# Recurrence of a hybrid layer: values and SA, keys, and y's two score matrices stacked in the rows of one product

### What is the reference?

```python
def step(S, inp):
    r_t, lw_t, k_t, v_t, kk_t, a_t = inp
    sa = jnp.einsum('bhij,bhj->bhi', S, -kk_t)
    S = (S * jnp.exp(lw_t)[:, :, None, :]
         + sa[..., None] * (kk_t * a_t)[:, :, None, :]
         + v_t[..., None] * k_t[:, :, None, :])
    y = jnp.einsum('bhij,bhj->bhi', S, r_t)
    return S, y
```

### What does the change do?

Values and SA are stored in one buffer VS, a chunk's values in its own half of the rows and its SA in the other half; both keys by tokens go into BS in the same way, and y's two masked score matrices into YM. The state's update and y's last product then contract over 128 rows at once. `from_values` and the second half of `from_tokens` fall away. To bring the pieces to their rows, the outputs of G and SA, and the keys of B0, go to the other chunk's half (`across`) for every head, and the copies and masks are split by halves of the rows. The sample step at the end is changed alike.

```diff
-        tok = [sb(f"tok{p}", [128, 3, 512]) for p in range(2)]
-        LB = [sb(f"LB{p}", [128, 8, 2, CH]) for p in range(2)]
-        MK = sb("MK", [128, 8, 2, CH])
+        VS = [sb(f"VS{p}", [128, 2, 512]) for p in range(2)]
+        BS = [sb(f"BS{p}", [128, 2, 512]) for p in range(2)]
+        L0 = sb("L0", [128, 8, CH])
+        MK = sb("MK", [128, 8, CH])
+        YM = [sb(f"YM{p}", [128, 2, 8, CH]) for p in range(2)]
...
-        def spot(h, c):
-
-            return chunk(c ^ (h % 2))
+        def across(c):
+
+            return chunk(1 - c)
 
         def out_g(h, c):
-            return P_EO[spot(h, c), c, 64 * (h // 2):64 * (h // 2) + 64]
-
-        def row_of(x, rows, h, c):
-            return x[rows, 256 * c + 64 * (h // 2):256 * c + 64 * (h // 2) + 64]
+            return P_EO[across(c), h % 2, 64 * (h // 2):64 * (h // 2) + 64]
+
+        def all_g(rows):
+            return P_EO[rows, :, 0:256].rearrange("p e (m v) -> p e m v", m=4)
...
-            def from_values(b, c):
+            def solve_head(b, c, h):
+
+                return eng.matmul(out_g(h, c), XTF[b % 2][across(c), h, :], G[across(c), 64 * h:64 * h + 64],
+                                  start=False, stop=(h == 7), skip_group_check=True)
+
+            def solve(b, c):
+
+                eng.wait_ge(ev("g_kept"), 2 * b + c + 1)
+                for h in range(8):
+                    ins = solve_head(b, c, h)
+                ins.then_inc(ev("sa_made"), 1)
+
+            def to_state(b, c):
 
                 p = b % 2
                 if b or c:
                     eng.wait_ge(ev("st_kept"), 2 * b + c)
                 if c == 0:
                     eng.wait_ge(ev("scored"), before(b, 7) + levels(b) + 1)
-                for h in range(8):
-                    eng.matmul(out_st(half(h), h), tok[p][chunk(c), 2, 64 * h:64 * h + 64], tok[p][chunk(c), 0, 64 * h:64 * h + 64],
-                               start=(h < 2), stop=False, skip_group_check=True)
-
-            def solve_head(b, c, h):
-
-                return eng.matmul(out_g(h, c), XTF[b % 2][spot(h, c), h, :], row_of(G, spot(h, c), h, c),
-                                  start=False, stop=(h == 7), skip_group_check=True)
-
-            def solve(b, c):
-
-                eng.wait_ge(ev("g_kept"), 2 * b + c + 1)
-                for h in range(8):
-                    ins = solve_head(b, c, h)
-                ins.then_inc(ev("sa_made"), 1)
-
-            def to_state(b, c):
-
-                p = b % 2
                 eng.wait_ge(ev("sa_kept"), 2 * b + c + 1)
                 for h in range(8):
-                    ins = eng.matmul(out_st(half(h), h), tok[p][spot(h, c), 1, 64 * h:64 * h + 64], row_of(SA, spot(h, c), h, c),
-                                     start=False, stop=(h >= 6), skip_group_check=True)
+                    ins = eng.matmul(out_st(half(h), h), BS[p][:, c, 64 * h:64 * h + 64], VS[p][:, c, 64 * h:64 * h + 64],
+                                     start=(h < 2), stop=(h >= 6), skip_group_check=True)
                 ins.then_inc(ev("st_made"), 1)
...
-                        ins = eng.matmul(out_y(chunk(c), h), LB[p][spot(h, c), h, 1, :], row_of(SA, spot(h, c), h, c),
+                        ins = eng.matmul(out_y(chunk(c), h), YM[p][:, c, h, :], VS[p][:, c, 64 * h:64 * h + 64],
...
-                rows = spot(h, c) if kind == RK_B0 else chunk(c)
+                rows = across(c) if kind == RK_B0 else chunk(c)
...
-                        ins = eng.matmul(P_C[chunk(c), o:o + 64], LB[f % 2][chunk(c), h, 0, :], X[chunk(c), h, :],
+                        ins = eng.matmul(P_C[chunk(c), o:o + 64], L0[chunk(c), h, :], X[chunk(c), h, :],
...
-            def from_tokens(f, y):
+            def from_tokens(f):
 
                 p = f % 2
                 if f:
                     eng.wait_ge(ev("sa_kept"), 2 * f)
                     eng.wait_ge(ev("y_centred"), f)
-                if y:
-                    eng.wait_ge(ev("g_begun"), f + 1)
                 for h in range(8):
                     for c in range(2):
-                        ins = eng.matmul(out_y(chunk(c), h) if y else out_g(h, c), MK[chunk(c), h, y, :], tok[p][chunk(c), 0, 64 * h:64 * h + 64],
-                                         start=(y == 0 and h < 2), stop=False, skip_group_check=True)
-                ins.then_inc(ev("tokens_made" if y else "g_begun"), 1)
+                        ins = eng.matmul(out_g(h, c), MK[chunk(c), h, :], VS[p][chunk(c), c, 64 * h:64 * h + 64],
+                                         start=(h < 2), stop=False, skip_group_check=True)
+                ins.then_inc(ev("tokens_made"), 1)
...
                     from_state(b, 0)
-                    from_values(b, 0)
...
-                        from_tokens(f, 0)
+                        from_tokens(f)
...
                 turn_kd(f)
                 if f == TAIL:
-                    from_tokens(f, 0)
-                from_tokens(f, 1)
+                    from_tokens(f)
...
             def keep_g(b, c):
 
                 eng.wait_ge(ev("as_made"), 2 * b + c + 1)
-                eng.copy(heads(G, 2)[:, c, :], P_EO[:, c, 0:256]).then_inc(ev("g_kept"), 1)
+                eng.copy(by_parity(G[across(c), :]), all_g(across(c))).then_inc(ev("g_kept"), 1)
 
             def keep_sa(b, c):
 
                 eng.wait_ge(ev("sa_made"), 2 * b + c + 1)
                 if c == 0 and b:
                     eng.wait_ge(ev("yo_made"), b)
-                eng.copy(heads(SA, 2)[:, c, :], P_EO[:, c, 0:256]).then_inc(ev("sa_kept"), 1)
+                eng.copy(by_parity(VS[b % 2][across(c), c, :]), all_g(across(c))).then_inc(ev("sa_kept"), 1)
 
             def keep_tok(f, n):
 
                 eng.wait_ge(ev("tok_made"), 3 * f + n + 1)
                 if n == 0 and f >= 2:
                     eng.wait_ge(ev("mixed"), f - 1)
-                eng.copy(tok[f % 2][:, n, :], (P_A, P_B, P_C)[n][:, :]).then_inc(ev("tok_kept"), 1)
+                for c in range(2):
+                    rows = across(c) if n == 1 else chunk(c)
+                    ins = eng.copy((VS, BS, BS)[n][f % 2][rows, c, :], (P_A, P_B, P_C)[n][rows, :])
+                ins.then_inc(ev("tok_kept"), 1)
...
                 bank = (P_D, P_A, P_B, P_C)[n]
-                out = (LB[f % 2], MK)[n // 2][:, :, :, :].rearrange("p (m e) a b -> p e m (a b)", e=2)[:, n % 2, :, :]
-                mask = const[:, (C_PAIR if f < TAIL else C_PAIR_DEC) - 1, :].unsqueeze(1).to_broadcast([128, 4, 128])
-                eng.tensor_tensor(out, heads(bank[:, :], 4), mask, ALU.mult).then_inc(ev("product_kept"), 1)
+                kind = (C_PAIR if f < TAIL else C_PAIR_DEC) - 1
+                step(eng.tensor_tensor(every_other((L0, MK)[n // 2], n % 2), heads(bank[:, :], 4)[:, :, 0:CH],
+                                       const[:, kind, 0:CH].unsqueeze(1).to_broadcast([128, 4, CH]), ALU.mult))
+                for c in range(2):
+                    rows = (across(c), chunk(c))[n // 2]
+                    ins = eng.tensor_tensor(every_other(YM[f % 2][rows, c, :, :], n % 2), heads(bank[rows, :], 4)[:, :, CH:2 * CH],
+                                            const[rows, kind, CH:2 * CH].unsqueeze(1).to_broadcast([CH, 4, CH]), ALU.mult)
+                ins.then_inc(ev("product_kept"), 1)
...
-                step(eng.tensor_tensor(heads(vb[:, :], 8), heads(tok[p][:, 0, :], 8), by_head(bonus[:, b, :]), ALU.mult))
+                for c in range(2):
+                    step(eng.tensor_tensor(heads(vb[chunk(c), :], 8), heads(VS[p][chunk(c), c, :], 8), bonus[chunk(c), b, :].unsqueeze(2).to_broadcast([CH, 8, RW_N]), ALU.mult))
```

More of the change, by code:

```diff
@@ L967, in recur @@
         G = sb("G", [128, 512])
-        SA = sb("SA", [128, 512])
         sq = sb("sq", [128, 512])
@@ L979, in recur @@
         srow = sb("srow", [128, 4, 512])
-        STd = sb("STd", [128, NSEQ // 2, 4, 2, RW_N])
+        STd = rkf[(TAIL - 1) % 3].rearrange("p c s w -> p (c s w)")[:, 0:NSEQ // 2 * 8 * RW_N].rearrange("p (q m s v) -> p q m s v", q=NSEQ // 2, m=4, s=2)
         sumd = X.rearrange("p (s m) v -> p s m v", s=2)
@@ L1064, in load_rk @@
                     eng.dma_start(rkf[f % 3][:, c, 0:RK_B0, :], rk3[:, c, 0:RK_B0, k:k + 128]).then_inc(ev(f"rk_in{f % 3}"), 16)
-                eng.dma_start(rkf[f % 3][half(0), :, RK_B0, :], rk3[half(0), :, RK_B0, k:k + 128]).then_inc(ev(f"rk_in{f % 3}"), 16)
                 for c in range(2):
-                    eng.dma_start(rkf[f % 3][half(1), :, RK_B0, spot(1, c)], rk3[half(1), :, RK_B0, k + CH * c:k + CH * c + CH]).then_inc(ev(f"rk_in{f % 3}"), 16)
+                    eng.dma_start(rkf[f % 3][:, :, RK_B0, across(c)], rk3[:, :, RK_B0, k + CH * c:k + CH * c + CH]).then_inc(ev(f"rk_in{f % 3}"), 16)
             def load_hk(f):
@@ L1222, in to_state @@
                 p = b % 2
+                if b or c:
+                    eng.wait_ge(ev("st_kept"), 2 * b + c)
+                if c == 0:
+                    eng.wait_ge(ev("scored"), before(b, 7) + levels(b) + 1)
```

(34 more changed lines are left out.)

### What did one profiled run look like?

The page is one execution under the profiler, slowest core; times in us unless marked ns, Lnnn a source line. Parts: engine busy times, 40 slices in busy tenths (PEclk is TensorE's granted clock), DMA queues, the critical chain, the costliest instruction groups (busy, mean ns, idle before and its releaser), DMA issues. The chain is left out here.

```text
span 3033.1 us, 82931 instructions
## 1 busy us (share of the span) xinstructions
PE 2806.8 (93%) x34821; PEld 1652.2 (54%) x34822; DVE 1405.8 (46%) x3460; ACT 843.7 (28%) x1846; POOL 335.8 (11%) x571
## 2 busy tenths in 40 slices
PE   6988999999999969999999699958999999999988
PEld 2432445455454547777777455534555555555543
DVE  3246365655566636676667445452222222222218
ACT  2357243343344413333333122110000000000005
POOL 0000000000000000000001000002222222222223
PEclk8999999999999989999999799978999999999999
DMA  8641123223242297555662685553897678778758
GB/s 293 214 142 46 67 93 130 80 95 115 92 151 91 92 250 182 143 142 158 173 163 85 206 290 217 219 222 132 301 336 269 219 286 299 283 260 301 281 201 342
DMA packets 373523, 580.75 MB, mean 191 GB/s; under 512 B 48110, under 2 KB 236838, under 8 KB 370248
## 3 DMA queue, kind: packets, MB, share of 16 engines
q1 hardware_dynamic: 318056, 483.56, 46.7%
q0 software_dynamic: 18832, 70.53, 6.6%
q10 hardware_dynamic: 36432, 23.70, 2.7%
HBM read 412.09 MB, written 165.60 MB: 190 GB/s over the span
## 5 line engine op out<-in xcount | busy, mean ns | idle before, releaser
L476 PE MATMUL pj_P<-pj_hT,pj_wc 128*128 128x448 f32 (+2 forms) x1600 | 592.3, 518 | 0.9 <-ACT pj_stage L609 0.9
L2651 PE MATMUL moe_PG<-wgu,moe_xT 128*32 128x256 f32 x9600 | 550.2, 381 | 0.0
L476 PEld LDWEIGHTS pj_P<-pj_hT,pj_wc 128*128 128x128 f32 x1600 | 294.6, 189 | 258.0 <-issue 241.5
L2651 PEld LDWEIGHTS moe_PG<-wgu,moe_xT 128*32 128x32 f32 x9600 | 296.9, 110 | 206.2 <-issue 26.2
L2481 DVE TENSOR_TENSOR moe_sg<-moe_sg,moe_PG 128x128 f32<-128x128 f32 x150 | 43.2, 288 | 555.3 <-ACT moe_sg L2530 555.3
L2662 PE MATMUL moe_PTY<-wd,moe_hT 128*32 128x256 f32 x4800 | 286.5, 379 | 0.6 <-DVE moe_hT L2486 0.6
L2530 ACT ACTIVATE moe_sg<-moe_PG 128x128 f32<-128x128 f32 x150 | 41.6, 277 | 792.5 <-PE moe_PG L2651 792.5
L2069 PE MATMUL merge_PO<-merge_w,merge_mT 128*128 128x512 f32 x544 | 239.6, 599 | 0.0
L2662 PEld LDWEIGHTS moe_PTY<-wd,moe_hT 128*32 128x32 f32 x4800 | 155.9, 110 | 103.5 <-DVE moe_y L2474 0.8
L2069 PEld LDWEIGHTS merge_PO<-merge_w,merge_mT 128*128 128x128 f32 x544 | 102.7, 191 | 123.9 <-issue 123.1
L2573 POOL DMA_INDIRECT moe_xg<-scratch_h,moe_row x154 | 149.9, 973 | 125.8 <-POOL moe_xc L2586 113.3
(11 more groups left out here) (415 smaller groups left out, 4050.0 us busy)
## 6 DMA issues: line engine op xcount, KB each, us to landing
wgu<-in_w_gate SPq DMA_DIRECT2D x32, 2048.0 KB
wgu<-in_w_up SPq DMA_DIRECT2D x32, 2048.0 KB
wd<-in_w_down SPq DMA_DIRECT2D x32, 2048.0 KB
re_hkf<-scratch_hk SPq DMA_DIRECT2D x60, 640.0 KB, 7.9
scratch_y_rows<-merge_zeros SPq DMA_DIRECT2D x51, 512.0 KB, 4.7
scratch_hk<-pj_hk SPq DMA_DIRECT2D x16, 1344.0 KB
scratch_y_rows<-moe_y ACTq DMA_DIRECT2D x604, 32.0 KB
scratch_rk<-pj_rk SPq DMA_DIRECT2D x16, 1120.0 KB, 4.4
```

Of the source, the lines that this page charges most:

```text
L476: ins = eng.matmul(bank[:, 0:wp], wc[:, j, k, :], hT[:, k, k0:k0 + wp], start=(k == 0), stop=(k == KD - 1), skip_group_check=True)
L2651: ins = eng.matmul(PG[32 * q:32 * q + 32, 0, 0:256].rearrange("p (a b) -> p a b", a=2), x_rows, wgu[p][:, :, k, 128 * q:128 * q + 128], st ...
```

### How fast was the old version?

| | |
|---|---|
| median of 3 runs | 3036.24 us (3033.16 to 3047.82) |
| profiled execution: its time, its span | 3034.87 us, 3033.1 us |
| granted TensorE clock, mean | 0.971 of full speed |
| TensorE busy 1500 to 1600 us | 91.54 us of 100 |
| VectorE busy 1500 to 1600 us | 67.57 us of 100 |
| ScalarE busy 1500 to 1600 us | 32.69 us of 100 |

### What happened to the run time?

The edit hardly moved the run time (+0.31%).

The changed kernel takes 3046.31 us (median of 20 runs, 3042.53 to 3053.92), the kernel before 3036.59 us (median of 20, 3029.83 to 3047.82): a ratio of 1.0031, interval 1.0021 to 1.0040, so 0.3% or 9.7 us slower.

A forecast was written before the change was run, and what follows sets the result against it. It took the recurrence to be bound by TensorE, VectorE and ScalarE handing work round in fixed order. 0.7 + 0.5 + 0.3 - 0.3 = 1.2 us per pair, times 16 is 19 us: 3036 becomes 3055, range 3020 to 3080.

The forecast's parts named there:

- the longer products: Remaining token pass and y's products, two abreast instead of four: 1.15 instead of 0.65 us each, about half exposed, +0.5 us per pair.
- the solve and the copies: Solve in one quadrant and ScalarE's half-height copies of G, SA, values and keys: +0.3 us per pair, an estimate.
- Removing the products gains little: Second token pass and two value passes, ahead of turning the second key: 0.3 us of gain out of 2.3 per pair.
- The masks: VectorE's four mask operations become three narrower ones each: +2.3 us, against 1.55 slack before the first Y product, 0.7 late.
- The products in two quadrants or one: TensorE's token pass and y's products +0.5 us per pair; solve in one quadrant with ScalarE's half-height copies +0.3.
- the first sentence: In the recurrence three engines hand work round in fixed order; removing a product pays only where TensorE ended the wait.
- The forecast's other side: TensorE ends most recurrence waits: 2.3 us go, some 1.3 return, 1.0 us times 16, time 3020 us; faster given 0.17.

### Why was the prediction right in direction and range, and wrong in its sum?

The prediction was 3055 us (3020 to 3080), slower; the change took 3046.31, a ratio of 1.0031 (1.0021 to 1.0040). That agreement is partly luck: it left out the largest term and gave the longer products, the solve and the copies too little.

Three words are used below. The loop is 15 of the 16 pairs, from the first pair's state update of the HGRN half to the last pair's. "Issue" is idle time of TensorE that no other engine ended. The large loads are hk, the inputs of the HGRN half, 2.6 MB per pair; with them left out of both kernels most "issue" goes, and a pair shows its chain of work undisturbed.

**The main cause.** The change lengthens the chain of work of every pair by 2.38 us (31.12 to 33.50 us in undisturbed pairs, with the large loads left out of both kernels); over 16 pairs that alone would be 38 us. It shows as 9.7 us because the kernel before was not held by that chain: its pairs took 34.1 us on average (511.94 for 15) where the chain needs 31.1, and 32.4 us of the loop were gaps in which TensorE waited for its own instructions to be fetched (all 34 gaps over 0.3 us close 1.2 to 1.7 us after a packet of the instruction queue has landed). The changed kernel's pairs take 34.2 us (512.49 for 15), with 6.9 us of such gaps instead of 32.4 and 31 us of waits for VectorE and ScalarE instead of 2. With the large loads left out, the kernel before takes 3018.4 us and the changed one 3049.7: 31 us apart instead of 10.

Why the gaps shrank so far in the changed kernel is not shown. It has a longer chain and fewer instructions to fetch (95 packets of 16 KB in the loop instead of 103). With the products removed alone there were 95 packets too, and 29 us of waits for the two other engines, and yet 24.9 us of gaps were left; so neither is enough by itself. That the two loops come out within 0.55 us of each other is chance as far as the runs tell.

**Removing the products gains little: right.** The prediction held that the removed passes, 2.3 us per pair, lie ahead of work that VectorE's state update holds, and gave them 0.3 us. On the chain it is 0: from the end of the inverse to the next state update it is 3.45 us in both kernels without the large loads, and the second key is still turned when the update ends. With the products removed alone, and the loads in place, the shortest pair took 31.19 us, no less than the chain's 31.12. That loop was still 11.5 us shorter (511.94 to 500.40), 0.8 per pair, with "issue" down from 32.4 to 24.9 us. The prediction had no term for this.

**The masks: right, and nearly in size.** It said that four mask operations of 0.69 us become twelve of 0.42, that the masks end 2.3 us later, and that the first Y product (a step of the inverse that writes the bank which the last mask reads, and so waits for it) would start 0.7 us late. In undisturbed pairs the stretch of the masks on VectorE grew by 2.38 us (4.06 to 6.44). The slack was 1.55, as forecast, so 0.83 us of it is exposed. The product started 1.22 us late: 0.24 more because the first mask starts later, for its scores end later beside the solve in one quadrant, and 0.15 from the last mask's end to the product's start. Splitting the masks alone in the kernel before cost 0.20% (0.05 to 0.35%).

**The products in two quadrants or one: right in mechanism, undersized.** The forecast was +0.5 of 1.0 us for y's product and the token pass, and +0.3 for the solve and the copies. On the undisturbed chain the stretch between the first Y product and y's product grew by 0.50 us (there lie the solve in one quadrant and the copies of G and SA), which with the 0.24 above makes 0.74 instead of 0.3. From the start of y's product to the copy of HGRN's turned key, with both longer products, it grew by 0.65 instead of 0.5. Together, 1.22 + 0.50 + 0.65 = 2.37 us, where the prediction had 1.2 net. Yet the new layout put alone into the kernel before cost nothing (ratio 1.0001, 0.9988 to 1.0014): TensorE's busy time in the loop grew by 15.4 us and "issue" fell by 13.2. Nor did the split copies (0.9997, 0.9983 to 1.0011).

**The step that failed** is the first sentence, that a removed product pays only where TensorE, and not VectorE or ScalarE, ended the wait. The waits of the kernel before named a fourth: "issue", 32 us in the loop, at changing lines. The prediction read the order of work in one pair that held such gaps (it took 32.95 us, with two gaps of 0.57) and took its waits for the chain's. Per pair its sum of 1.2 us was half of what the chain grew by, and 16 times that sum was twice the 9.7 us that came: two errors that work against each other.

**The forecast's other side** (TensorE ends most waits, so the time falls to 3020 us) did not come, though TensorE was in fact late in the kernel before, through its instructions and not its products.

**Where the 9.7 us lie** is known only roughly: outside the loop. In the two profiled executions the 15 pairs differ by 0.55 us, the first step by 5.1 and the end of the recurrence by about 6. Without the large loads, the first step is 2.0 us longer in the changed kernel (31.4 and 33.4, at a mean granted clock of 0.89 in both) and the end 5.4. The end holds the 16th pair and the samples' step; the first step has no other pair's work to hide the masks:

```profile
1103.51 1.15 PE L1280 MATMUL re_P<-held_ident,re_XT 64*64 64x64 f32 x32 [1.27 <-DVE re_XT L1744]
```

```profile
1105.65 1.97 PE L1273 MATMUL re_P<-held_ident,re_XT 64*64 64x64 f32 x32 [2.37 <-DVE re_XT L1744]
```

Before (first row), TensorE waits 1.27 us for the masks of the first step and then runs at full clock; after (second row), it waits 2.37 us and the same product takes 1.97 instead of 1.15 us, at a granted clock of 0.50, its lower level of 1.2 GHz. The mean granted clock of the first step was 0.93 before and 0.80 after. The masks can bring this by themselves: with them split alone in the kernel before, the wait was 2.51 us, the product took 1.97 and the first step 38.1 us instead of 31.4. In the changed kernel without the large loads the wait was 2.11 us and the product took 1.15, so the fall does not come each time. Over all executions the mean granted clock hardly differs (0.9683 in 20 of the changed kernel, 0.9686 in 30 of the kernel before), which speaks against the clock making much of the 9.7 us; how much stays open.

The Trainium skill, in "Runtime: NRT & Kernel Launch", section "Instruction fetch mechanics", says that an engine's sequencer fetches its instructions in 16 KiB blocks by a DMA queue of its own while it executes, and that the cost is mostly hidden. The trace agrees with the blocks (2.59 MB in 158 packets) and not with the hiding: with code of many small products beside large loads, 32 of 512 us were exposed.

### What carries over to other kernels?

Before costing a change on one engine's chain, look at what ended its idle time: where idle time that no engine ended, at wandering lines, makes up several per cent (here 32 of 512 us), the pair seen in the trace is not the chain, and a delay of the chain can cost nothing, as the new layout by itself did. Here leaving out large loads was worth 33 us of the loop, and removing 7% of TensorE's instructions 11.5. Stacking halves of a contraction saves products, but an elementwise operation cut to half the rows took as long as the whole one (a mask of 256 columns 0.42 us on 64 rows and on 128), so the split must be paid by slack on that engine. Where routing depends on the data, a run that leaves work out must be read by stretches.

### What did the runs show of the hardware that was not expected?

- TensorE was held up by the fetch of its own instructions: 34 gaps of 0.3 to 2.6 us in 512 us, each closing 1.2 to 1.7 us after a 16 KB packet of the instruction queue landed. Leaving out 2.6 MB of loads per pair cut the idle time that no engine ended from 32.4 to 8.6 us, with the same number of packets (103), which took as long (1.14 and 1.12 us on average).
- Waits for other engines were not lost time in this stretch: the changed kernel has 31 us of them in its loop, and 26 us fewer of the fetch.
- Without the loads the undisturbed pairs repeat to 0.01 us (33.50 or 33.51 in eleven of 15 pairs of the changed kernel).
